# First weight slots and w_out requested at other points, tile 1's squares one pair ahead, two running sums on VectorE

**Profiler page.** How to read it: one execution, slowest core, us unless ns; L and a number is a source line. 1 busy time by engine, 2 the same in 40 slices (tenths; PEclk the granted TensorE clock), 3 DMA queues, 4 the chain that set the end, 5 groups by cost and what they waited for, 6 DMA issues and landing times.

```text
span 724.7 us, 11490 instructions; the slowest of 8 cores (717.8 to 724.7 us)
## 1 busy us (share of the span) xinstructions
PE 677.5 (93%) x3632; PEld 324.1 (45%) x3704; DVE 448.9 (62%) x592; ACT 322.1 (44%) x627; POOL 188.0 (26%) x283
## 2 busy tenths in 40 slices
PE   2878699999999899999999999999999999999995
PEld 1444244545444444444444444444444444444442
DVE  3396565785756778888888342226777777743222
ACT  4343454637346656666565231115454554522111
POOL 3184400400500334534343200001433423320000
PEclk9998989999999999999999999999999999999998
DMA  8964931415476968784434322333444343002421
GB/s 212 214 139 120 215 121 71 183 41 187 109 170 233 217 113 159 129 152 78 81 67 71 87 88 102 116 117 92 85 86 77 70 87 59 1 3 79 151 91 59
DMA packets 22776, 82.08 MB, mean 113 GB/s; under 512 B 2923, under 2 KB 3435, under 8 KB 22589
## 3 DMA queue, kind: packets, MB, share of 16 engines
q0 software_dynamic: 9360, 35.26, 28.4%
q1 hardware_dynamic: 13357, 46.08, 17.9%
HBM read 98.19 MB, written 18.40 MB: 161 GB/s over the span
## 4 chain that ended last, share of the span: by engine, by line
PE 84%; DMA 5%; issue 3%; POOL 3%; DVE 3%; ACT 2%; SPq 0%; DVEq 0%; ACTq 0%; POOLq 0%
PE PS L321 51%; PE PS L401 30%; DMA regX<-w_out 3%; PE PS L334 2%; DMA regX<-xp 2%; PE PS L445 1%; POOL regY L1122 1%; ACT hbuf L538 0%; POOL regZ L1094 0%; POOL regZ L1093 0%; DVE regY L798 0%; DVE regZ L950 0%; DVE regX L911 0%; ACT regZ L538 0%; PE PS L377 0%
## 5 line engine op out<-in xcount | busy, mean ns | idle before, releaser
L321 PE MATMUL PS<-h2T,slots 128*128 128x512 bf16 x1373 | 306.7, 380 | 2.0 <-issue 0.2
L321 PEld LDWEIGHTS PS<-h2T,slots 128*128 128x128 bf16 x1408 | 136.5, 98 | 161.4 <-issue 1.4
L701 ACT ACTIVATE regZ<-PS,cst_sb 128x1024 f32<-128x1024 f32 x88 | 105.9, 1203 | 128.9 <-PE PS L321 128.8
L401 PE MATMUL PS<-regY,regX 128*128 128x512 bf16 x689 | 153.2, 380 | 0.8
L950 DVE SCALAR_TENSOR_TENSOR regZ<-PS,cst_sb,regZ 128x1024 f32<-128x1024 f32 x88 | 113.0, 1284 | 55.6 <-ACT regZ L712 20.0
L1173 POOL TENSOR_TENSOR regX<-regZ 128x1024 bf16<-128x1024 f32 x44 | 87.6, 1992 | 194.8 <-ACT regZ L717 194.8
L321 PE MATMUL PS<-regY,slots 128*128 128x512 bf16 x496 | 118.6, 393 | 1.2 <-issue 0.4
L955 DVE SCALAR_TENSOR_TENSOR regZ<-PS,cst_sb,regZ 128x1024 f32<-128x1024 f32 x88 | 113.0, 1284 | 6.3
L401 PEld LDWEIGHTS PS<-regY,regX 128*128 128x128 bf16 x704 | 68.8, 98 | 84.8
L321 PEld LDWEIGHTS PS<-regY,slots 128*128 128x128 bf16 x512 | 50.6, 101 | 59.9 <-issue 8.4
L538 ACT ACTIVATE hbuf<-slots 128x1024 bf16<-128x1024 f32 x16 | 16.9, 1056 | 126.3 <-DVE slots L989 126.3
(11 more groups left out here) (109 smaller groups left out, 468.0 us busy)
## 6 DMA issues: line engine op xcount, KB each, us to landing
slots<-w_str POOLq DMA_DIRECT2D x52, 512.0 KB, 5.9
regX<-xp SPq DMA_DIRECT2D x32, 512.0 KB, 7.4
x1d<-regX SPq DMA_DIRECT2D x16, 512.0 KB, 3.0
slots<-x1d SPq DMA_DIRECT2D x16, 512.0 KB, 3.3
yp<-slots SPq DMA_DIRECT2D x16, 512.0 KB, 2.6
regY<-w_down POOLq DMA_DIRECT2D x11, 512.0 KB, 5.0
regX<-w_out POOLq DMA_DIRECT2D x1, 2048.0 KB, 23.9
stf_sb<-st_ffn SPq DMA_DIRECT2D x1, 704.0 KB, 4.5
```

Of the source, the lines that this page charges most:

```text
L321: ins = e.matmul(out, lhsT=w[:, k, half * 128:(half + 1) * 128], rhs=rhsT[:, k, cols], start=k == 0, stop=k == 7)
L401: ins = e.matmul(bank(2 * u + half)[0:n, :], lhsT=lhsT(k), rhs=w[:, k, half * 512:(half + 1) * 512], start=k == first, stop=k == last)
L701: e.activation(out=t[:, h, 2:1026], in_=unit(where("up", H, j, h)), func=AF.Identity, scale=cc(C_FW + 3 * c), bias=cc(C_FB + c)).then_inc( ...
```

**Old kernel.**

- time, median of 3: 727.8 us
- the profiled execution's own time: 726.52 us
- its span, slowest core (others 717.8 to 722.6): 724.7 us
- PE busy: 677.5 us, 93%
- DVE busy: 448.9 us, 62%
- ACT busy: 322.1 us, 44%
- POOL busy: 188.0 us, 26%
- w_out, one request of 2048 KB: sent, and time to landing: at 65.61 us, 23.9 us

**Computes.**

```python
def _layer(x, ...):
    h = _rmsnorm(x, norm_mix)
    proj = h @ w_in                                      # [u | gb | gc | v], 512 channels each
    # head group A: trailing means over 2, 4, 8, 16 positions, minus the token
    d, new_pool = _multi_scale_pool(u, prev_pool, start_pos)
    a = jnp.einsum('btgc,gcd->btgd', d, w_pool).reshape(Bn, T, POOL_W) * pool_scale
    # head group B: short gated convolution
    conv, new_conv = _causal_dwconv(gc * v, prev_conv, conv_w)
    b = gb * conv
    x = x + jnp.concatenate([a, b], axis=-1) @ w_out
    # channel mixer
    h = _rmsnorm(x, norm_ffn)
    up = h @ w_up                                        # 2 * 2816 channels
    upc, new_ffn = _causal_dwconv(up, prev_ffn, ffn_conv_w)
    upc = upc + ffn_conv_b
    val, gate = upc[..., :D_FF], upc[..., D_FF:]
    x = x + (jax.nn.silu(gate) * val) @ w_down
    return x, new_pool, new_conv, new_ffn                # then a final RMSNorm
```

**Modification.**

- GpSimd requests slot 0 when x0_1 has landed (it was x0_0), and slots 1 to 7 when x0_3 has landed (it was x0_2).
- TensorE transposes x0s after pair 0 of tile 0's blocks and no longer ahead of it.
- In tile 0 the squares and the scaling of x1_0, x1_2 and x1_3 stand one pair earlier in the orders of ScalarE and VectorE.
- The running sums over 16 and 8 positions (seven additions of up to 526 columns for each tile) stand in VectorE's order, just ahead of the means that use them, and no longer in GpSimd's.
- GpSimd requests w_pool and w_out at pair 3 of tile 0 (it was pair 6), and w_out in two halves, of which the fold waits for the first alone.
- The small tile's pooling has four input buffers (it had two), in a part of h2T that is not yet in use, so that ScalarE doesn't wait for GpSimd between them; GpSimd does this pooling later in its order.
- On the SP queue x2_3 is requested ahead of the residual blocks; in the up projection two VectorE copies of h3 stand ahead of a pair of taps.

```diff
-XSTAT = ({2: 0, 3: 1, 5: 2, 6: 3},) + 2 * ({1: 0, 2: 1, 4: 2, 5: 3},)
+XSTAT = ({1: 0, 3: 1, 4: 2, 5: 3},) + 2 * ({1: 0, 2: 1, 4: 2, 5: 3},)
...
+        Us = [h2T_f32[:, i * 304:(i + 1) * 304].rearrange("p (b c) -> p b c", c=19) for i in range(4)]
+        Um = [h2T_f32[:, 1216 + i * 31:1216 + (i + 1) * 31] for i in range(4)]
...
@@ tensor: in_proj, out_block
                     in_main(t, p)
                     if t == 0:
+                        if p == 0:
+                            turn("x0s", 6)
                         in_small(p)
...
-                e.wait_ge(*l_wout())
+                e.wait_ge(*l_wout0())
...
-            turn("x0s", 6)
             in_proj(0)
...
@@ scalar: post_uu
                         e.wait_ge(*in_sm(p))
-                        if j < 2:
-                            e.wait_ge(*stp_new(j + 2))
-                            e.wait_ge(*d_new_s(j + 2))
-                        e.activation(out=Um[b][:, 15:31], in_=sub(half)[:, 0:16], func=AF.Copy).then_inc(*um_new.now(j))
+                        e.activation(out=Um[j][:, 15:31], in_=sub(half)[:, 0:16], func=AF.Copy).then_inc(*um_new.now(j))
...
@@ vector
+            def sums(t, j):
+
+                W = WINDOWS[j]
+                e.wait_ge(*u_head(t, j))
+                e.wait_ge(*u_new(t, j))
+                steps = (AB[0], AB[1], AB[0], AB[1]) if W == 16 else (AB[0], AB[1], AB[0])
+                cur, m = U[j % 2], 1
+                for si, to in enumerate(steps):
+                    lo = 15 - (W - 2 * m)
+                    if si:
+                        e.wait_ge(*summed_p(t, j, si - 1))
+                    ins = e.tensor_tensor(out=to[:, lo:527], in0=cur[:, lo:527], in1=cur[:, lo - m:527 - m], op=ALU.add)
+                    ins.then_inc(*(summed_p.now(t, j, si) if 2 * m < W else pooled.now(t, j)))
+                    cur, m = to, 2 * m
+
             def pool_far(t, j):
 
+                sums(t, j)
                 e.wait_ge(*pooled(t, j))
-                mean(t, j, PB[j % 2])
+                mean(t, j, AB[1] if j == 3 else AB[0])
...
                     if p % 2 == 0:
                         taps(t, j)
+                    if p == 2:
+                        pool_far(t, 3)
                     if p == 3:
-                        pool_far(t, 3)
-                    if p == 4:
                         pool_far(t, 2)
...
@@ gpsimd
             def load_w_out():
-                e.dma_start(out=w_out_sb[:].rearrange("p a b -> p (a b)"), in_=w_out[:, :]).then_inc(*l_wout.now())
+                for q, landed in enumerate((l_wout0, l_wout1)):
+                    e.dma_start(out=w_out_sb[:, 4 * q:4 * q + 4, :].rearrange("p a b -> p (a b)"),
+                                in_=w_out[:, q * 4 * D:(q + 1) * 4 * D]).then_inc(*landed.now())
...
             def in_proj(t):
                 for p in range(8):
-                    if p == 1:
-                        sums(t, 3)
-                    elif p == 3:
-                        sums(t, 2)
                     if t == 0:
                         if p % 2 == 0:
                             small_conv(p // 2)
                         if p == 3:
-                            small_pool(3)
-                        elif p == 4:
-                            small_pool(2)
-                        elif p == 6:
                             load_w_pool()
                             load_w_out()
+                        elif p == 4:
+                            small_pool(3)
+                        elif p == 6:
+                            small_pool(2)
                             small_pool(1)
                         elif p == 7:
                             small_pool(0)
...
-            e.wait_ge(*l_xn[0]("x0_0"))
+            e.wait_ge(*l_xn[1]("x0_1"))
             load_slot(0)
-            e.wait_ge(*l_xn[2]("x0_2"))
+            e.wait_ge(*l_xr[3]("x0_3"))
             for p in range(1, 8):
                 load_slot(p)
...
@@ sync
-            for i in range(3):
+            for i in range(4):
                 load_xn(f"x2_{i}")
             for i in range(4):
                 load_xr(0, i)
-            load_xn("x2_3")
```

More of the change, by code:

```diff
@@ L123, in build_nc @@
         h2T = sb("h2T", [128, 8, SEQ], BF16)
+        h2T_f32 = h2T[:].rearrange("p a b -> p (a b)").bitcast(F32)
+        Us = [h2T_f32[:, i * 304:(i + 1) * 304].rearrange("p (b c) -> p b c", c=19) for i in range(4)]
+        Um = [h2T_f32[:, 1216 + i * 31:1216 + (i + 1) * 31] for i in range(4)]
         EsV = Esave[:].rearrange("p (h c) t -> p h c t", h=2)
@@ L146, in build_nc @@
         o += 2 * 527
-        PB = [regY[:, o + i * 527:o + (i + 1) * 527] for i in range(2)]
         o += 2 * 527
@@ L178, in build_nc @@
         o += 128
-        Us = [regZ[:, o + i * 304:o + (i + 1) * 304].rearrange("p (b c) -> p b c", c=19) for i in range(2)]
-        o += 608
         As = [regZ[:, o + i * 304:o + (i + 1) * 304].rearrange("p (b c) -> p b c", c=19) for i in range(2)]
         o += 608
-        Um = [regZ[:, o + i * 31:o + (i + 1) * 31] for i in range(2)]
-        o += 62
         Am = [regZ[:, o + i * 31:o + (i + 1) * 31] for i in range(2)]
@@ L221, in sub @@
             return PS[:, 7, k * NSM:(k + 1) * NSM]
-        l_cst, l_xs, l_xs2, l_stp, l_stc, l_stf, l_gfin, l_wpool, l_wout, l_wdown = (
-            sig(n, 16) for n in ("l_cst", "l_xs", "l_xs2", "l_stp", "l_stc", "l_stf", "l_gfin", "l_wpool", "l_wout",
-                                 "l_wdown"))
+        l_cst, l_xs, l_xs2, l_stp, l_stc, l_stf, l_gfin, l_wpool, l_wout0, l_wout1, l_wdown = (
+            sig(n, 16) for n in ("l_cst", "l_xs", "l_xs2", "l_stp", "l_stc", "l_stf", "l_gfin", "l_wpool",
+                                 "l_wout0", "l_wout1", "l_wdown"))
         l_slot = [sig(f"l_slot{i}", 16) for i in range(8)]
@@ L412, in out_block @@
                         e.wait_ge(*folded(3))
+                        e.wait_ge(*l_wout1())
                 token_block(lambda k: aT[t % 2][:, k, i * 128:(i + 1) * 128], 128, w_out_sb, KORDER2, KORDER2[0], KORDER2[-1],
@@ L558, in post_uu @@
                     for half, (kind, j) in enumerate(PAIRS[p]):
-                        b = j % 2
                         e.wait_ge(*in_sm(p))
-                        if j < 2:
-                            e.wait_ge(*stp_new(j + 2))
-                            e.wait_ge(*d_new_s(j + 2))
-                        e.activation(out=Um[b][:, 15:31], in_=sub(half)[:, 0:16], func=AF.Copy).then_inc(*um_new.now(j))
-                        e.activation(out=Us[b][:, :, 15:19], in_=v3(sub(half)[:, SOFF:NSM]),
+                        e.activation(out=Um[j][:, 15:31], in_=sub(half)[:, 0:16], func=AF.Copy).then_inc(*um_new.now(j))
+                        e.activation(out=Us[j][:, :, 15:19], in_=v3(sub(half)[:, SOFF:NSM]),
                                      func=AF.Copy).then_inc(*us_new.now(j))
                         e.wait_ge(*um_new(j))
-                        e.activation(out=Usave[:, j, :], in_=Um[b][:, 16:31], func=AF.Copy).then_inc(*usave_m.now(j))
+                        e.activation(out=Usave[:, j, :], in_=Um[j][:, 16:31], func=AF.Copy).then_inc(*usave_m.now(j))
                 for half, (kind, j) in enumerate(PAIRS[p]):
@@ L795, in turn @@
                     else:
+                        if name == "h0_0":
+                            e.wait_ge(*d_new_s(0))
                         to = h2T[:, :, seq(name) * 128:(seq(name) + 1) * 128]
@@ L961, in up_proj @@
                         small_taps(0)
-                    up_taps(H, j, 0)
                     if H == 0 and j in (1, 2):
                         turn(f"h3_{j + 1}")
+                    up_taps(H, j, 0)
                     if H == 0 and 0 < j < NFF - 1:
@@ L1030, in _ @@
                     e.memset(invcnt[:, g, t:t + 1], 1.0 / (t + 1))
+            for j in range(4):
+                e.memset(Um[j][:, 0:15], 0.0)
             for i in range(2):
-                e.memset(Um[i][:, 0:15], 0.0)
                 e.memset(Xcv[i][:, 0, 0:2], 0.0)
@@ L1077, in small_pool @@
             def small_pool(j):
-                W, b = WINDOWS[j], j % 2
-                if j < 2:
-                    e.wait_ge(*d_new_s(j + 2))
+                W = WINDOWS[j]
+                if j < 3:
+                    e.wait_ge(*d_new_s(j + 1))
                 if j == 3:
                     e.wait_ge(*l_stp())
-                e.tensor_copy(out=Us[b][:, :, 0:15], in_=stp_sb[:, j, :, :]).then_inc(*us_hist.now(j))
+                e.tensor_copy(out=Us[j][:, :, 0:15], in_=stp_sb[:, j, :, :]).then_inc(*us_hist.now(j))
                 e.wait_ge(*us_hist(j))
@@ L1086, in small_pool @@
                 e.wait_ge(*us_new(j))
-                e.tensor_copy(out=stp_sb[:, j, :, :], in_=Us[b][:, :, 4:19]).then_inc(*stp_new.now(j))
-                um, us, m, si = Um[b], Us[b], 1, 0
+                e.tensor_copy(out=stp_sb[:, j, :, :], in_=Us[j][:, :, 4:19]).then_inc(*stp_new.now(j))
+                um, us, m, si = Um[j], Us[j], 1, 0
```

(8 more changed lines are left out.)

**After the run.** Run time went up by 0.73%.

The kernel after takes 732.65 us (median of 9 runs), the one before, run beside it on the same chip, 727.57 us. The ratio is 1.0073, with a 95% interval of 1.0054 to 1.0092: slower by 0.7%. The ratio, like those of the experiments, leaves out the executions of a second, slower state, in which four cores of the chip run at a lower granted clock; the medians still hold them. The profiled run's span is 728.9 us against 724.7 us.

A forecast was written before the change was run, and what follows sets the result against it. TensorE, busy for 93% of the span, was taken as the bound; gains of 9, 8 and 3.5 us less 2.5 us lost made 18 us, so 709.5 us was forecast, with a range of 703 to 717 us.

The forecast's parts named there:

- 9 us won at the fold: At the fold: w_out, requested some 30 us earlier, lands ahead; the 6.49 us wait and 2.5 us slow restart go.
- 8 us at tile 1's blocks: Transposes of tile 1's blocks: earlier squares, no GpSimd sums and four small buffers remove 8 of 10 us of waits.
- 3.5 us at the start: Start: x0s's 2.51 us wait and transposes leave the path, x0_3 lands 2 us sooner, a new wait costs 1 us.
- 2.5 us lost to VectorE: Sums on VectorE: room in tiles 0 and 1; late in tile 2, holding PSUM units; 2.5 us lost, mostly there.
- The up and down projections don't change: Up and down projections: no gain or loss was expected there.
- The strongest way to the other side: VectorE bounds all four tiles, adding 22 us; tile 1's waits stay, only w_out's 9 us won; about 741 us; slower: 0.04.

**Why the prediction was wrong.**

I forecast 709.5 us, the sum of four terms: 9 us won at the fold, 8 us at tile 1's blocks, 3.5 us at the start, and 2.5 us lost to VectorE. The kernel took 732.65 us instead of 727.57 us.

- **The step that failed first: VectorE "has room" in tiles 0 and 1, and loses 2.5 us in all.** The main cause of the outcome is that the sums over 16 and 8 positions stand in VectorE's order: with them put back on GpSimd (and the two means that use them one pair later), and all else of the change kept, the kernel took 715.02 us, so they cost 17.6 us where I had put 2.5. Put alone into the kernel before, they made it 10.8 us slower (738.47 us). I had priced a step about rightly (0.75 us; it took 0.78) and then compared busy shares. The price is paid in another way: VectorE works in a fixed order, TensorE waits for single pieces of it (a gate, a copy, a scaling), and what stands ahead of them delays them. In tile 2, where I had expected VectorE to hold PSUM units, seven steps put off the scaling of a block of tile 3, TensorE waited 3.32 us for it, the next sixteen matmuls took 6.10 us where 3.62 us are usual, and the stage went from 30.3 to 37.2 us, though VectorE was less busy in a window of it than before (16.95 of 20 us for 17.81). That share hid that there was no room: VectorE worked without a pause above 0.32 us from 36.90 to 63.03 us in tile 0 and from 138.99 to 154.37 us in tile 2, right up to the pieces that TensorE waited for. By stage the sums cost 3.5 us in tile 0's projection, 4.5 us in tile 1's and 6.7 us in tile 2's (the kernel after against the one with the sums back on GpSimd), and the rest in the output projections and in tile 3. The one other place that was tried was no way out: at the end of each tile the sums left the kernel at 732.90 us, with new waits of 3.3 to 4.4 us behind them.
- **8 us from the waits for tile 1's blocks: about 2.6 us came, even without the sums on VectorE.** With the sums on GpSimd tile 0's projection took 46.4 us, before 47.4 us, and of the 46.4 us 1.6 us are the transposes of x0s and the wait for its copy, which before stood ahead of it. The squares did come earlier and the three waits for the scaling went, but the next piece of the same chain took over: TensorE could not transpose block x1_3 until VectorE had copied block x1_2 out of the same PSUM bank, and that copy stood behind VectorE's own sums over 4 and 2 positions. A wait of 4.32 us was left there. Moving that one copy ahead of the sums brought the projection to 41.8 us, so that some 7 of the 8 us were won, and the kernel to 710.58 us, about 4 us less. I had read the releaser of each wait and not what stood second.
- **9 us from the early request of w_out: the mechanism was right, the size 7.4 us.** W_out was sent 27.9 us earlier. The wait of 6.5 us and the slow matmuls after it were gone in the trace after the change. With the sums on GpSimd the stage shrank from 40.8 to 33.4 us, 7.4 us; with them on VectorE it kept 2.9 us of that.
- **3.5 us at the start: nothing clear.** On the slowest cores TensorE's first pair began at 19.65 us instead of 21.39 us, 1.7 us earlier, but x0s's transposes and the short wait for their copy (1.18 us, about as forecast) then took 1.6 us behind that pair. And the start itself spreads by as much: 19.0 to 21.7 us on the eight cores before, 18.3 to 20.1 us after, 18.6 to 20.8 us with the same start and the sums back on GpSimd. The blocks didn't land 2 us sooner: the squares of x0_3 began at 14.07 us instead of 14.41 us, and those of x0_2 later than before, at 12.19 instead of 11.46 us.
- **"The up and down projections don't change": wrong, by 4 us in the change's favour.** The two copies of h3 that were moved up in VectorE's order stand where the kernel before had a wait of 2.93 us and a slow restart early in the up projection; with them there is a wait of 0.3 us at most. From its start to the end the three kernels with this edit that were split by stage took 487.4 to 488.0 us, the two without it 491.8 and 491.3 us. No run moves these copies alone, so that they are the cause is read from the traces and not shown by itself.

The strongest way to the other side that I named, VectorE as the bound of all tiles at 741 us, had the right cause at 4% and too crude a form: VectorE was without a break only in stretches, the waits for the scaling of tile 1's blocks did go, and the loss was waits of up to 4.4 us with a slow restart behind most of the longer ones, 17.6 us where it had 22.

**What to carry to other kernels.**

Before work is moved to an engine with idle time, find which of that engine's pieces the bounding engine waits for, and what the move puts ahead of them in the order. Look for stretches without a pause ahead of those pieces and not at the busy share: here 5.4 us of additions in each tile, on an engine busy for 62% of the span, cost 17.6 us, while the slower GpSimd did them beside the chain. When a wait is to be removed, read who would release the same instruction second; and count for a wait of some 3 us the slow matmuls that can follow it, which here cost 1.7 to 2.5 us more.

**What the runs showed of the hardware.**

VectorE's pieces were longer while GpSimd added. In the kernel before, on the timeline of all engines, GpSimd's four steps (three more follow at 39.71 us) and two VectorE pieces beside its steps:

```profile
...
33.92 5.14 POOL L1122 TENSOR_TENSOR regY<-regY 128x526 f32<-128x526 f32 x4 [4.46 <-ACT regY L579]
...
36.56 1.37 DVE L778 TENSOR_SCALAR hbuf<-regX,rs_all 128x1024 bf16<-128x1024 f32 x1
...
41.42 1.35 DVE L827 SCALAR_TENSOR_TENSOR regY<-regY,cst_sb 128x512 f32<-128x512 f32 x1
...
```

Elsewhere in the same kernel both kinds took 0.75 us. VectorE's copies out of PSUM were not longer: the one at 140.61 us, beside GpSimd's steps of tile 2 (136.75 to 142.40 us), took 1.21 us as elsewhere (1.21 to 1.23 us). The Trainium skill, "GPSIMD Engine Reference", section "Specifications", says that GpSimd shares its SBUF interfaces with VectorE, with contention for VectorE instructions that have two SBUF inputs or run in a 2-port mode. The trace agrees for the second piece above, which has two SBUF inputs; whether the first runs in such a mode, no trace here shows. The Trainium skill, on the same page in section "Engine selection", calls VectorE about twice as fast for additions of two inputs. Here it was 5.14 us on GpSimd before against 3.11 us on VectorE after the change for the same four steps, 1.65 times. For this kernel the stretching was the smaller cost: with the sums on GpSimd, stretching and all, the kernel was 17.6 us faster.

Not every wait slowed TensorE down. After waits of 2.25, 2.81, 3.32 and 4.42 us (after the change) the next sixteen to thirty-two matmuls took 1.7 to 2.5 us more, and from 60 to 70 us, around the longest of them, the mean granted clock was 0.66. After 2.19 us (before) and 1.21 and 1.76 us (after) the next matmuls ran at full speed, and so they did after 3.26 us with the sums at the end of each tile and, with the sums alone put on VectorE, after another wait of 2.81 us; the length of the wait alone doesn't tell.
